# Row squares from transposed columns, a second key buffer, memory products beside the row products, one scan

## The diff under test

- The squares come from the transposed columns: for each step ScalarE squares `xta` and `xtb` into one of two buffers `xsq`, VectorE adds them up in `acc`, and eight products by a column of ones (`row_sums`) give the sums of the 1024 rows. The 16 halves of x aren't loaded; the memory's four are, into buffers of their own. One `statistics` and one `norms` serve x and memory, inside the column loop, and the factors are spread there (`spread_x` in two halves, through one bank, `SIDE`).
- Some columns are loaded and prepared a step earlier (`COLUMNS_AT`), and the bias products go from ahead of the loop into it.
- `q1` leaves the column loop for the fill, in which narrow units alternate with wide ones. The splits of `xa` and of `q1` go from VectorE to GpSimd.
- Memory units go to the row products, three in each round. Their banks are 6 and 7.
- Keys of heads 1 and 3 have a buffer of their own (`gk_odd`); keys of heads 0 and 1 are both taken from PSUM after the column loop.
- The five scans become one, over all 1024 tokens, with a factor that is 0 at the start of a chunk and 1 elsewhere (`restart`).
- ScalarE's tables are loaded by hand: one set for exp and ln, another for SiLU, and sqrt at the end only.
- The GLA heads are placed at new times.

```
-FILL = ([("gk2", 0), ("gk2", 1), *units_of("q2")[0:5], ("gk2", 2), *units_of("q2")[5:9], ("gk2", 3), *units_of("q2")[9:12],
-         ("gk3", 0), *units_of("q2")[12:16], ("gk3", 1), ("gk3", 2), ("gk3", 3)] + memory_units(0, 5)
-        + [("dk0", 0)] + memory_units(5, 6) + [("dk0", 1)] + memory_units(6, 7) + [("dk0", 2)] + memory_units(7, 8) + [("dk0", 3)])
+WIDE, NARROW = [u for name in ("gk2", "gk3", "dk0") for u in units_of(name)], units_of("q1") + units_of("q2")
+FILL = [u for n, wide in enumerate(WIDE) for u in (wide, *NARROW[len(NARROW) * n // len(WIDE):len(NARROW) * (n + 1) // len(WIDE)])]
...
-        out += [("q0", k), ("q1", k), ("xa", k)]
-    out += FILL + units_of("m0")
-    for d in range(1, MS):
-        out += among(units_of(f"m{d}"), units_of(f"w{d - 1}"), 0, 1)
+        out += [("q0", k), ("xa", k)]
+    out += FILL
+    for d in range(MS):
+        m, w = units_of(f"m{d}"), units_of(f"w{d - 1}") if d > 0 else []
+        out += m[0:2] + w[0:1] + m[2:3] + memory_units(d, d + 1) + w[1:2] + m[3:4] + w[2:4]
...
-BY_DVE = [name in ("q0", "q1", "xa", "mt") or i % 2 == 1 and name[0] == "w" or name in GATES and (i % 4 == 1 or u - 1 in DV_ENDS)
+BY_DVE = [name in ("q0", "mt") or i % 2 == 1 and name[0] == "w" or name in GATES and (i % 4 == 1 or u - 1 in DV_ENDS)
...
+COLUMNS_AT = {k: (k,) if k < 5 else (5, 6) if k == 5 else (k + 1,) if k < 10 else (11, 12) if k == 10 else (k + 2,) if k < 14 else () for k in range(KT)}
+SUMS_AT = UNITS.index(("xa", 12))
+NORM_UNIT = UNITS.index(("q0", 13))
+X_SPREAD_AT = (UNITS.index(("xa", 14)), UNITS.index(("q0", 15)))
+MEM_SPREAD_AT = UNITS.index(("gk2", 0))
+BIAS_AT = (UNITS.index(("xa", 2)), UNITS.index(("xa", 4)))
...
-HEAD_US = (10.5, 30.7, 51.0, 71.0)
-STAGE_US = (0.0, 0.0, 0.6, 3.6, 5.0, 6.2, 7.6, 14.0, 18.0)
+HEAD_US = (3.5, 22.0, 41.0, 60.5)
+STAGE_US = (0.0, 0.0, 0.5, 3.5, 4.5, 5.5, 6.5, 12.5, 16.5)
...
+                if k > 0:
+                    if k > X_TMP:
+                        act.wait_ge(x_added, k - X_TMP + 1)
+                    act.activation(xsq[k % X_TMP][:, 0:TOK_A], xta[:, k, :], ACT.Square)
+                    act.activation(xsq[k % X_TMP][:, TOK_A:SEQ], xtb[:, k, :], ACT.Square).then_inc(x_sq, 1)
...
+                else:
+                    dve.wait_ge(x_sq, k)
+                if k > 0:
+                    dve.wait_ge(x_added, k)
+                    dve.tensor_tensor(acc, acc, xsq[k % X_TMP], ALU.add).then_inc(x_added, 1)
...
-                    for first, end in [(CHUNK * a, CHUNK * a + CHUNK) for a in range(SEGS)] + [(SPAN, SEQ)]:
-                        scan = dve.tensor_tensor_scan(e2[:, first:end], ones[:, 0:1].to_broadcast([P, end - first]), e2[:, first:end], 0.0,
-                                                      ALU.mult, ALU.add)
+                    dve.tensor_tensor_scan(e2[:, :], restart, e2[:, :], 0.0, ALU.mult, ALU.add).then_inc(g_scan, 1)
...
+            def row_sums():
+                pe.wait_ge(x_added, KT)
+                pe.wait_ge(bias_copied, 2)
+                pe.wait_ge(ones_set, 1)
+                for b in range(NBLK):
+                    mm = pe.matmul(ps[:, SIDE, b:b + 1], acc[:, b * P:(b + 1) * P], ones[:, 0:1], start=True, stop=True)
+                mm.then_inc(x_sums, 1)
...
+            def keys_in(h):
+                if h < 2:
+                    act.wait_ge(keys_done, h + 1)
+                else:
+                    act.wait_ge(unit_used, END[f"gk{h}"])
+                    act.wait_ge(g_a, h - 1)
+                act.activation(gks[h % 2][:, 0:512], ps[:, GK_BANK[f"gk{h}"], :], ACT.Copy).then_inc(gk_act, 1)
...
+            act.preload_act_table_set("natural_log_exp_and_others")
```

More of the change, by code:

```diff
@@ L95, in units_of @@
     return [(name, i) for i in range(n)]
[L98 to L103, removed]
 def memory_units(first, end):
@@ L200 @@
 ROWS = 2 + NBLK
[L201 to L223, removed]
+HALVES = [(n, c) for n in range(2) for c in range(2)]
+COLUMNS_AT = {k: (k,) if k < 5 else (5, 6) if k == 5 else (k + 1,) if k < 10 else (11, 12) if k == 10 else (k + 2,) if k < 14 else () for k in range(KT)}
+X_TMP = 2
+HALF_AT = {UNITS.index(("q0", 6 + n)): n for n in range(len(HALVES))}
+SQUARES_AT = {UNITS.index(("xa", 11)): (0, 1), UNITS.index(("q0", 12)): (2, 3)}
+SUMS_AT = UNITS.index(("xa", 12))
[3 more added lines that the diff above has]
+BIAS_AT = (UNITS.index(("xa", 2)), UNITS.index(("xa", 4)))
+SIDE = 5
+Q_BANKS = {f"q{j}": 4 for j in range(3)}
 GK_BANK = {f"gk{h}": 2 - 2 * (h % 2) for h in range(N_GLA)}
 LR_BANK = 6
-SPREAD_BANKS, MEM_SPREAD_BANK = (4, 5), 4
-MK_BANK, MV_BANK = 2, 3
-DK_BANK = {f"dk{g}": 0 for g in range(N_DIL // 2)}
+MK_BANK, MV_BANK = 6, 7
+DK_BANK = {f"dk{g}": 0 if g else 2 for g in range(N_DIL // 2)}
 G_BANK = 3
@@ L233 @@
 LB, TB, OB = 4, 6, 7
-BANKS_AFTER = {"m0": "dk0", "m1": "mw", "w0": "q2", **{f"m{d}": f"m{d - 2}" for d in range(2, MS)}, "dv0": f"m{MS - 2}",
+BANKS_AFTER = {"q1": "q0", "q2": "q1", "m1": "dk0", "w0": "q2", **{f"m{d}": f"m{d - 2}" for d in range(2, MS)}, "dv0": f"m{MS - 2}",
                "g0": f"m{MS - 1}", "g1": "g0", "g2": "g1", "g3": "g2", "o0": "dv2", "o1": "g3", "o2": "dk5", "o3": "dk5"}
@@ L252 @@
 G_KEYS_IN, G_SPLIT, G_Z, G_SUMS, G_QUERIES, G_DECAY, G_KEYS, G_SCORES, G_TURN = range(9)
-HEAD_US = (10.5, 30.7, 51.0, 71.0)
-STAGE_US = (0.0, 0.0, 0.6, 3.6, 5.0, 6.2, 7.6, 14.0, 18.0)
+HEAD_US = (3.5, 22.0, 41.0, 60.5)
+STAGE_US = (0.0, 0.0, 0.5, 3.5, 4.5, 5.5, 6.5, 12.5, 16.5)
 KEYS_IN_US, SPLIT_US = -4.0, -3.0
-STEP_US = {"gk2": 1.39, "gk3": 1.39, "q2": 0.7, "mw": 1.39, "dk0": 0.96}
+STEP_US = {"gk2": 1.39, "gk3": 1.39, "q1": 0.7, "q2": 0.7, "dk0": 0.96}
 def gla_stages():
@@ L279 @@
 GLA_AT = gla_stages()
-SCORES_AT = (UNITS.index(("dk0", 1)), KT // 2 - 1)
+SCORES_AT = (UNITS.index(("dk0", 2)), KT // 2)
 LAST_SCORES_AT = (UNITS.index(("dk0", 3)), KT - 1)
@@ L352, in build @@
             brow = sb("brow", [N_DIL, ROW], F32, ph)
+        with ExitStack() as ph:
+            gk_odd = sb("gk_odd", [P, SEQ], F32, ph)
         with ExitStack() as ph:
@@ L572, in _ @@
                 if name == "xa" and i + 1 < KT:
-                    columns(i + 1)
+                    for c in COLUMNS_AT[i + 1]:
+                        columns(c)
                 if u == FIRST["q0"] + 3:
@@ L581, in _ @@
                     sp.dma_start(nwb[:, :], gla_norm_w[0:1, :].to_broadcast([P, DV])).then_inc(gla_in, 16)
-                for j in HALF_AT.get(u, ()):
-                    half(j)
+                if u in HALF_AT:
+                    half(HALF_AT[u])
                 slot, _, before = RAW_SLOT[u]
@@ L878, in mix_hi @@
                 act.activation(mixed(True, b0, nb), ps[:, ROUND_BANK[r], 0:nb * P].rearrange("p (k c) -> p k c", c=P), ACT.Copy).then_inc(m_hi, 1)
+            act.preload_act_table_set("natural_log_exp_and_others")
+            for u in range(AHEAD):
+                hi(u)
             act.dma_start(tab_sb[:, :], dist_table).then_inc(tab_in, 16)
@@ L882, in _ @@
             act.dma_start(rel_sb[0:BUCKETS, :], rel_bias).then_inc(tab_in, 16)
-            for u in range(AHEAD):
-                hi(u)
-                if u == 1:
-                    store_biases()
             for u in range(NU):
@@ L947, in lo @@
                 if name == "q0":
-                    columns_lo(i)
+                    for c in COLUMNS_AT[i]:
+                        columns_lo(c)
                 if not BY_DVE[u]:
```

283 lines of the change are left out of this document (137 added, 146 removed).

## What the kernel has to compute

```
h = rmsnorm(x, norm_pre_w)
proj = h @ w_in      # dq, dk, dv, gq, gk, gv, g_lr, mq, gate
a = dilated_attention(dq / 8, dk, dv, rel_bias)          # 12 heads of 64
log_alpha = log_sigmoid(g_lr @ w_gla_gate2 + b) / 16
o_gla = gla_attention(gq, gk, gv, log_alpha, gla_norm_w) # 4 heads, dk 128, dv 256
kv = rmsnorm(mem, mem_norm_w) @ w_mem_kv
o_mem = softmax(mq @ mk.T) @ mv                          # 4 heads of 64
y = (concat(a, o_gla, o_mem) * silu(gate)) @ w_out
x + rmsnorm(y, norm_post_w)
```

## Baseline

| | |
|---|---|
| median of 3 executions | 738.37 us (738.2 to 739.18) |
| profiled execution | 735.79 us |
| its span, slowest core (core 4) | 733.7 us (cores: 723.5 to 733.7) |
| TensorE products busy | 652.4 us, 89% |
| VectorE busy | 307.5 us, 42% |
| ScalarE busy | 366.2 us, 50% |
| GpSimd busy | 347.5 us, 47% |
| moved | 121.04 MB, mean 165 GB/s |

### One profiled run, no edit

How to read it: one execution, slowest core, us unless ns; L and a number is a source line. 1 busy time by engine, 2 the same in 40 slices (tenths; PEclk the granted TensorE clock), 3 DMA queues, 4 the chain that set the end, 5 groups by cost and what they waited for, 6 DMA issues and landing times. The chain is left out here.

```text
span 733.7 us, 10546 instructions; the slowest of 8 cores (723.5 to 733.7 us)
## 1 busy us (share of the span) xinstructions
PE 652.4 (89%) x3860; PEld 574.3 (78%) x3860; DVE 307.5 (42%) x560; ACT 366.2 (50%) x663; POOL 347.5 (47%) x285
## 2 busy tenths in 40 slices
PE   5999992699847697989999999999999999999894
PEld 3778881587746696768789999999998999999673
DVE  2656531665665772212122213132223433442586
ACT  3767653856353663334354437346446333334465
POOL 0000022465144342455465566666678666765673
PEclk9999996899978889999999999999999999999997
DMA  8999966343024324889864454455555534337472
GB/s 231 319 314 262 299 192 208 87 103 117 15 80 126 99 74 119 168 190 209 219 205 134 152 161 159 154 176 159 161 176 162 162 109 142 115 108 246 155 250 81
DMA packets 71605, 121.04 MB, mean 165 GB/s; under 512 B 11927, under 2 KB 26327, under 8 KB 71556
## 3 DMA queue, kind: packets, MB, share of 16 engines
q1 hardware_dynamic: 68864, 114.37, 54.7%
q0 software_dynamic: 2000, 4.79, 2.3%
q10 hardware_dynamic: 692, 1.22, 0.5%
HBM read 119.26 MB, written 6.99 MB: 172 GB/s over the span
## 5 line engine op out<-in xcount | busy, mean ns | idle before, releaser
L625 POOL TENSOR_TENSOR w_lo<-w_raw,w_hi 128x512 fp32r<-128x512 f32 x221 | 296.7, 1362 | 361.4 <-ACT w_hi L698 360.9
L698 ACT ACTIVATE w_hi<-w_raw 128x512 fp32r<-128x512 f32 (+1 forms) x314 | 189.7, 623 | 195.4 <-DMA w_raw<-in_w_units 52.6
L964 DVE TENSOR_TENSOR w_lo<-w_raw,w_hi 128x512 fp32r<-128x512 f32 x77 | 69.7, 910 | 118.6 <-ACT w_hi L698 118.2
L1465 PE MATMUL ps<-hTa_hi,w_hi 128*128 128x352 f32 (+1 forms) x352 | 95.3, 352 | 11.8 <-POOL w_lo L625 5.9
L1465 PE MATMUL ps<-hTa_lo,w_hi 128*128 128x352 f32 (+1 forms) x352 | 88.5, 333 | 0.0
L1416 PE MATMUL ps<-w_hi,hTa_hi 128*128 128x256 f32 x288 | 81.3, 282 | 0.0
L1417 PE MATMUL ps<-w_lo,hTa_hi 128*128 128x256 f32 x288 | 80.1, 278 | 0.0
L1418 PE MATMUL ps<-w_hi,hTa_lo 128*128 128x256 f32 x288 | 80.1, 278 | 0.0
L1465 PE MATMUL ps<-hTa_hi,w_lo 128*128 128x352 f32 (+1 forms) x320 | 79.5, 330 | 0.0
L1465 PEld LDWEIGHTS ps<-hTa_hi,w_hi 128*128 128x128 f32 x352 | 57.9, 193 | 19.9 <-issue 7.9
L1465 PEld LDWEIGHTS ps<-hTa_lo,w_hi 128*128 128x128 f32 x352 | 58.9, 191 | 0.0
(11 more groups left out here) (245 smaller groups left out, 1239.6 us busy)
## 6 DMA issues: line engine op xcount, KB each, us to landing
w_raw<-in_w_units SPq DMA_DIRECT2D x274, 256.0 KB, 3.6
w_raw<-in_x SPq DMA_DIRECT2D x32, 256.0 KB, 7.3
xta<-in_x_t SPq DMA_DIRECT2D x16, 384.0 KB, 6.2
mix<-in_x SPq DMA_DIRECT2D x8, 512.0 KB, 9.4
at_b<-in_x SPq DMA_DIRECT2D x8, 512.0 KB, 9.6
bias_tables<-bias_rows SPq DMA_DIRECT2D x12, 320.0 KB, 7.6
over_v<-in_w_units SPq DMA_DIRECT2D x14, 256.0 KB, 4.0
w_raw<-in_w_units SPq DMA_DIRECT2D x16, 192.0 KB, 8.5
```

Of the source, the lines that this page charges most:

```text
L625: pool.tensor_tensor(low(u), raw(u), r32(w_hi[:, u % PARTS, :]), ALU.subtract).then_inc(lo_pool, 1)
L698: act.activation(dst[:, 0:n], src[:, 0:n], ACT.Copy).then_inc(hi_done, 1)
L964: dve.tensor_tensor(low(u), raw(u), hi, ALU.subtract).then_inc(lo_dve, 1)
L1465: mm = pe.matmul(out_, wt, (thi, tlo)[part], start=first and n == 0 and opens, stop=final and n == len(passes) - 1 and closes)
```

## Measured

New time over old: 0.9709, so faster.

The changed kernel takes 717.72 us (median; 717.51 to 730.14) against 738.77 us for the kernel before in the same runs: ratio 0.9709, 95% interval 0.9683 to 0.9734. It is faster by 21 us, where 36 were forecast. Its profiled execution took 717.75 us with a span of 716.0 on the slowest core, core 0; the cores lie between 701.0 and 716.0, a spread of 15 us where before it was 10.

A forecast was written before the change was run, and what follows sets the result against it. TensorE was taken as the bound, held up by two late inputs and VectorE's in-order queue. Removable waits and low clock of 65.6 us, plus 0.6, less new costs, gave 35.9 us saved: 702 us, range 686 to 724.

The forecast's parts named there:

- likeliest case: Whole kernel: time of 692 to 711 us, around the forecast of 702; chance 0.45.
- Step 1: Column loop: squares from on-chip columns remove waits of 13.0 and 4.4 us; steps take 4.42 us; new waits 2.5 us.
- lockstep: Rival, column loop: ScalarE and VectorE take turns, steps of 7.4 us, 48 us more, 747 us; chance 0.04.
- returned wait: Rival, column loop's end: sums, roots and diagonals starve the splits, the 13 us return, 715 us; chance 0.07.
- Step 2: Column loop: bias products moved into it cost 1.8 us, one-column row sums 2.5 us; the start gains 0.6 us.
- Step 3: Row products: memory units moved there remove waits of 20.6 us; their transfers cost 3 us, bounds 0 and 16.
- Transfers bind the row products: Rival, row products: memory units not hidden, transfers cost 16 us instead of 3, 715 us; chance 0.10.
- Step 4: Fill: alternating wide and narrow units leaves 2 of 5.9 us of key-product waits; first row product keeps 1 of 3.8.
- Step 5: GLA heads in the fill: chains of 15 us, waits of 11 us plus 4 for low clock, 15 us; bounds 0 and 32.
- Chains locked out by GpSimd: Rival, GLA heads: chains of 18 to 19 us cost 32 us instead of 15, 719 us; chance 0.18.
- Step 6: Last head's turn: VectorE's early lower scores delay the masks, so TensorE waits 2.5 us.

The follow-up runs named there:

- experiment 2: Changed kernel with the transfers that write the dilated attention's bias tables moved from the row products to the fill: span 700.2 us (696.6 to 708.0).
- experiment 8: Kernel before, two separate runs: bias tables written in its fill, 734.5 us (ratio 0.9989); one scan for the five, 734.6 us (ratio 0.9856).
- experiment 1: Changed kernel with the hold: GpSimd waits with its splits from a head's keys until its queries are done; 716.8 us, ratio 0.9766, span 695.2.
- 3: Changed kernel with scores and turns planned 2 us later and later heads half to one us later: 714.1 us, ratio 0.9724, span 704.4.

## Afterwards

### Why the prediction was right, and where it wasn't

The time fell inside the range, but 7 us beyond the likeliest case (692 to 711), and the gain was 21 us for 36. The waits that were to go went. Two terms were too small: transfers in the row products, by four times on the slowest core, and the GLA heads, by more than half. Two small waits that did not come (3.5 us) hid a part of it, and that was luck. Of its own signs two failed: TensorE was to be idle for under 8 us in the row products and was for 13, at a transfer share of 0.76 and not near 0.9; and waits of 2 to 4 us a head were 2.8 to 5.7, just short of the 6 at which it called itself wrong.

- **What bounds the kernel.** TensorE and its late inputs: that reading held. The diagonals' wait (13.0) and the memory products' wait (20.6) are gone, as steps 1 and 3 say.
- **Step 1, squares.** Held. Undisturbed steps of the loop took 4.43 us, from

```profile
49.78 0.39 PE L1393 MATMUL ps<-w_hi,hTa_hi 128*128 128x512 f32 x1
...
54.21 0.39 PE L1393 MATMUL ps<-w_hi,hTa_hi 128*128 128x512 f32 x1
```

against 4.42 worked out, and the new waits are 1.7 and 1.5 us, 3.2 for 2.5. The size is right by luck in part: only the second, at step 10, stands at a doubled step; the first is at step 2, where nothing is doubled. No lockstep, no returned wait: these two rivals fell.
- **Step 2.** Held; the row sums took less than the chosen 2.5:

```profile
78.09 1.84 PE L1465 MATMUL ps<-ones,mix 128*128 128x1 f32 x16
```

Each of the two bias groups took 0.97 us, 1.9 together for 1.8.
- **Step 3, memory units.** The step that failed in size: 3 us taken, with 16 as its far bound. The row products are 8.8 us over the forecast on core 0, so the term was about 12 there; on cores 3, 5 and 7 it was 0 or less, on the others up to 5. (The term is counted from the row products of before, which held up to 5 us of such waits themselves; experiment 2 counts from none, hence its 5 to 19.) The fault is the argument "91 us of transfer in 101: the same share". A share says how much is moved, not whether each unit comes in time. With the tables out of the way (experiment 2) nothing is lost on any core, and without the memory units 1 to 5 us are (experiment 8): the tables and the units delay each other, and the slowest core pays most. "Transfers bind the row products", given 0.10, is what happened on the slowest core, with about three quarters of its price, together with the longer heads of step 5.
- **Step 4, fill order.** In the fill TensorE waited 3.3 us for GpSimd's lower parts (1.7 at L1393 and 1.6 at L1456) against 2, and nothing at the first row product against 1. Held. The 2.8 us at L1381 belong to the row products (249.0 us, a value product).
- **Step 5, GLA heads.** The chain was costed at 12.0 us quiet and 3 of contention. It took 18.2: the contention is 6, the far bound of what was allowed for it. It had been read from two neighbouring lines, 0.14 and 1.20 us, as one split's length a time. But a VectorE operation can lose a run of splits, 5.47 us for a single element. By the table the term was some 24 us for 15 (the fill's 6.4, the 3.5 that did not come, less 1.3 more at step 4). Waits of 17.9 us instead of 11 stood at the scores, and the scores after them ran wholly or mostly at the lower level (granted clock 0.56, 0.50, 0.62 and 0.65): 4.9, 5.6, 4.5 and 4.2 us where the earlier trace rows has 2.28 for ten of the twelve. "Chains locked out by GpSimd" (0.18, chains of 18 to 19 us) described this length, and its price of 719 is near the time by luck, since it puts all 17 us more in the heads, and only 6.4 us of the miss are in the fill. The hold settles that it is GpSimd (experiment 1); later scores give a third of that (3), so the plan has a part in it, but not the larger one. The one scan took 3.27 us, in the forecast's 2.3 to 3.6, and no table load stands between exp and ln.
- **Step 6, head 3's turn.** No wait where 2.5 us were forecast: the scores came so late that the masks were ready. It appears, 4.6 to 6.6 us, as soon as the queries are on time (experiment 1). The reading was right, its place in the sum was not: a wait behind a larger one is not added. And its size was 2.5 for 4.6 to 6.6.

In the Trainium skill (SBUF — State Buffer, two separate sides) the pair of ports shared by VectorE and GpSimd is an exclusive lock, held for a whole instruction by whichever starts first. Experiment 1 agrees with the lock (400 ns instead of 2977 with GpSimd held), and so do the 1.12 and 1.20 us, about the length of one split. The whole run of four goes beyond the rule: the product is recorded as starting 0.50 us before the first split, and ends with the last. Here the measurement decides.

What stays open: why one core loses 19 us to transfers and another 5, under the same program; why a product that begins during GpSimd's transfer issue loses the whole run behind it; and how the 6.4 us of the fill divide between waits and lower clock after them, which no run separates.

### What to carry to other kernels

When work is put on GpSimd, look at what it does to the shortest VectorE operation on a chain that TensorE waits for, and cost it at a run of GpSimd instructions, not one, where GpSimd issues a transfer of its own just before them; waits that held GpSimd back for 7.7 us in all (core 0) were worth 13 here. When work with transfers is moved to a full stretch, ask which transfers of that stretch could leave it, and read the slowest core, not the mean share. Put what a freed wait will uncover (here the last turn) next on the list, not into the same sum: with the hold, the tables and the earlier splits the kernel takes 689.99 us, 48 less than before, where the change as made gave 21.

### What the runs showed of the hardware

- A product of one element in each partition on VectorE takes 0.15 us alone. Beside GpSimd's splits of 1.23 us it took at most 1.29, but 3.77 to 5.54, until the last of three or four ended, where it began while GpSimd was issuing a transfer with the splits right behind (87 of 88 cases). The issue alone cost it nothing (0.16).
- A scan takes some 2.1 ns a column, with a broadcast factor or a full one: 2.29 us for 1024 columns with no split beside it, 3.27 beside splits.
- A one-column product with 128 x 128 float32 weights took 0.115 us a pass (16 in 1.84 us).
- DMA shares of 0.76 to 0.78 still cost TensorE 12.6 us of 130 on one core and 3.6 on another; at 0.56 they cost nothing.
